# Forgetting attention: the softmax denominators are inverted on VectorE instead of ScalarE, one weight difference on GpSimd is issued later, and the slot tables of that layer are new

## The chip, the core and the metric

The kernel runs on one core of a Trainium2 chip. The core has TensorE (matmuls, PE in the profile), VectorE (DVE), ScalarE (ACT), GpSimd (POOL) and SyncE (SP, which issues the DMAs). The engines run on their own and meet through semaphores. The metric is the device time of one execution in microseconds. Before the change the median of 3 runs was 1505.12 us (1504.88 to 1507.04).

## The reference, cut to what matters

One inference step of a trunk of two layers on 512 new frames ("prompt") and 64 frames of a running stream ("sample"), 576 columns together. Each layer adds a mixer and then a gated feed-forward block. Layer 0 has differential attention. Layer 1 has the forgetting attention (FoX) that the change is about: 16 heads of 64, a bias made of summed log-forget values, and a softmax per frame.

```python
def _fox_attend(q, k, v, cq, ck, q_pos, k_pos):
    s = jnp.einsum('bqhd,bkhd->bhqk', q, k, preferred_element_type=jnp.float32) * (FOX_HEAD_DIM ** -0.5)
    s = s + jnp.transpose(cq, (0, 2, 1))[:, :, :, None] - jnp.transpose(ck, (0, 2, 1))[:, :, None, :]
    allowed = k_pos[None, :] <= q_pos[:, None]
    p = jax.nn.softmax(jnp.where(allowed[None, None], s, -jnp.inf), axis=-1)
    return jnp.einsum('bhqk,bkhd->bqhd', p.astype(v.dtype), v)

proj = h @ w_qkvf            # q, k, v and, in the last 16 columns, the forget gate
logf = jax.nn.log_sigmoid(proj[..., 3 * FOX_WIDTH:].astype(jnp.float32) + b_f.astype(jnp.float32))
xp = xp + _swiglu(_rmsnorm(xp, norm_ffn[i]), ffn_w_in[i], ffn_w_out[i])
```

All data are float32.

## The kernel before, in words

Activations lie transposed, features on the 128 partitions and the 576 frames along the row (`xT`). Every float32 factor is split into a rounded high part and the rest (`w_hi` and `w_lo`, `xh` and `xl`), and a product is three matmuls: high by high, high by low, low by high (line 572, `slice_`). The 576 columns go as two halves of 288. A weight unit of 128 x 1024 is loaded by SyncE into `w_raw`. ScalarE rounds it (`w_hi`, line 910), and GpSimd or VectorE subtracts (`w_lo`, lines 1284 and 1411).

The mixer of a layer runs over 8 groups of two heads (h = 0, 1). Time is cut into slots, 24 for a group: in each slot TensorE does one eighth of a projection unit (six matmuls of 288 columns) for group g and pieces of the attention of group g-1. Which piece stands in which slot is set by tables of numbers (`F_SCORE`, `F_VT`, `F_PVS`, `F_PVP` for TensorE; `F_MAX`, `F_SCALE_O`, `F_O_LO` for VectorE; `F_EXP`, `F_O_HI` for ScalarE, and others). Each engine runs its pieces in its own program order, and semaphores tie them together; the numbers fix only the order within an engine. After the groups, the output projection `wo` runs in 80 steps, among which the attention of the last group stands; a further set of tables (`WO_FOX_...`) places its residual adds and the preparation of the next norm.

The pieces of the attention of one group in the FoX layer: scores into PSUM tile `sps` (lines 637, 643, 645; ten jobs, called jobs 0 to 9 here), row maximum on VectorE (`nmax`, line 1484), exponential on ScalarE (`pr`, 1028), transposition on TensorE through the one PSUM tile `tps` (660), copy out as high part on ScalarE (`pth`, `pts`, 1050) and low part on VectorE (`ptl`, `pts`, 1522), then the product with v into the one PSUM bank `ops`: first the sample part (`pv_sample`, 696), which ScalarE copies out at once and VectorE sums (`osum`, 1531), then the prompt part (`pv_prompt`, 708). `transpose_v` (673, 674) puts v through `tps` and `ops`; `vh` and `vl` (1010, 1512) take it out.

v carries columns of ones, so that half of the partitions of `ops` and `osum` hold the softmax denominator. Before the change, for every head, ScalarE takes the logarithm of the sample denominators (line 1065), the logarithm of the prompt denominators (1071) and exp(-x) of both (1073) into `rec`; VectorE multiplies prompt (1538) and sample (1539). The first of these frees `ops` (semaphore `o_scaled`), for which `pv_sample` and `transpose_v` wait. Then ScalarE rounds the result to `oh` (1083) and VectorE takes `ol` (1545).

At the start of the FoX layer, TensorE does the first unit, then waits for `f_hi` and `f_lo`, the split weights of the forget gate, before the first matmul of the gate's projection (line 786). `f_raw` is loaded when the last matmul of layer 0 is done. GpSimd's queue has at this place: the last `w_lo` of layer 0, `f_lo` (1295), then memsets of `vh`, `vl`, and twice `kb` (1299 to 1303), and small ones (1305 to 1309). The memsets of `vh` and `vl` wait for `acc_done`, the last add of the squares for the norm on VectorE (1378).

Of the kernel before, what the change touches and what calls it, by code (L numbers as in the profile page):

```python
# [20 lines left out]
G = 8  # L21
# [19 lines left out]
WO_FOX_HI_AT, WO_FOX_SQ_AT = (50, 50, 53, 53, 53, 55, 58, 69), (52, 52, 52, 57, 60, 60, 62, 70)  # L41
WO_FOX_LO_AT, WO_FOX_SUM_AT = (51, 57, 57, 61, 62, 62, 64, 67), (50, 57, 57, 58, 62, 64, 67, 69)
WO_FOX_RES_AT = (7, 12, 19, 29, 35, 47, 47, 48, 50, 50, 52, 57, 58, 63)
WO_FOX_SPLIT_AT = (1, 12, 18, 24, 31, 45, 48, 55)
# [31 lines left out]
F_PVS, F_TAKE_S, F_SUM_S = (7, 17), (8, 19), (7, 19)
F_PVP, F_SCALE_O, F_O_HI, F_O_LO = (15, 25), (16, 25), (17, 25), (17, 28)
F_LN_S, F_RECIP = (10, 21), (15, 25)
F_K, F_Q, F_V = (9, 17, 24)
F_K_HI, F_K_LO, F_AUG = (11, 21), (14, 22), (17, 21)  # L80
# [59 lines left out]
def encoder(nc, w_units, w_forget, x_in, small, cst, cst16, rope_tab, k_past, v_past, f_past,  # L140
# [3 lines left out]
    with ExitStack() as ctx:  # L144
# [3 lines left out]
        def sem(name):  # L148
            return ctx.enter_context(nc.semaphore(name))
# [204 lines left out]
        den_logs = sem("den_logs")  # L354
# [542 lines left out]
        def _(act):  # L897
# [378 lines left out]
        def _(pool):  # L1276
# [15 lines left out]
            def fox_layer():  # L1292

                pool.wait_ge(f_hi_done, 1)
                nc.gpsimd.tensor_tensor(f_lo[:], f_raw[:], f_hi[:].bitcast(F32), ALU.subtract).then_inc(f_lo_done, 1)
# [8 lines left out]
                pool.wait_ge(fox_set, 6)  # L1304
                nc.gpsimd.memset(kf[:, T:TQ], 0.0).then_inc(fox_set, 1)
# [52 lines left out]
        def _(dve):  # L1358
# [527 lines left out]
```

## Time and profile before

| | |
|---|---|
| time, median of 3 runs | 1505.12 us |
| the profiled execution | 1505.12 us, of it 1503.3 us span |
| mean granted TensorE clock | 0.995 of full |
| PE busy | 1464.5 us (97%) |
| DVE busy | 601.3 us (40%) |
| ACT busy | 609.9 us (41%) |
| POOL busy | 433.6 us (29%) |
| FoX layer, mixer | about 730 to 1040 us |

The span is the time between the first and the last instruction in the trace. Starts are in us from the span's start. A row of the timeline gives start, duration, engine, line, operation and tiles; in brackets, how long the engine stood idle before and whom it waited for. TensorE's matmuls are pipelined: two that start 0.13 us apart are each shown with about 0.3 us, so its busy time says only that it never stood empty.

### The profile page before, as it was taken

The page shows a single profiled execution, that of the slowest core. Times are in us where ns is not written, and L with a number is a line of the kernel's source. Part 1 is how long each engine was busy: PE and PEld are TensorE (multiplying, and loading weights), DVE is VectorE, ACT ScalarE, POOL GpSimd, SP SyncE. Part 2 cuts the span into 40 slices and gives each one's busy share as a digit, 9 for nine tenths or more (in the row PEclk, how much of TensorE's full clock was granted, in tenths as well). Part 3 has the DMA queues.
Part 4 walks back from the last instruction along what each step waited for, and adds up shares of the span by engine and source line. Part 5 has one row for each costly group of instructions (what it writes and reads, how often), then busy time and mean ns, then how long its engine had stood idle before and what let it go on. Part 6 is the DMA issues. An engine that isn't in the chain of part 4 may idle for free.

```text
span 1503.3 us, 28200 instructions
## 1 busy us (share of the span) xinstructions
PE 1464.5 (97%) x10911; PEld 1420.3 (94%) x10911; DVE 601.3 (40%) x1041; ACT 609.9 (41%) x1036; POOL 433.6 (29%) x216
## 2 busy tenths in 40 slices
PE   6999999999999999999999999999999999999996
PEld 6899999999999999999989998999999999999996
DVE  7788777441111111111366667663511111111112
ACT  4566666442222222222346766663522222222211
POOL 2000001344444444333400000003444444443431
PEclk9999999999999999999999999999999999999998
DMA  5433333222222222222332343322222222222222
GB/s 177 134 90 106 103 107 92 71 71 84 84 84 75 79 83 81 92 77 78 105 113 85 94 113 94 96 83 71 71 84 84 84 79 78 80 81 90 78 85 79
DMA packets 47592, 135.04 MB, mean 90 GB/s; under 512 B 6480, under 2 KB 11088, under 8 KB 47520
## 3 DMA queue, kind: packets, MB, share of 16 engines
q1 hardware_dynamic: 47520, 134.06, 29.1%
q8 instruction: 48, 0.79, 0.2%
q14 instruction: 24, 0.20, 0.0%
HBM read 111.22 MB, written 11.83 MB: 82 GB/s over the span
## 4 chain that ended last, share of the span: by engine, by line
PE 88%; DVE 4%; ACT 4%; issue 2%; DMA 1%; POOL 0%; SPq 0%; ACTq 0%; DVEq 0%
PE ps L572 77%; PE ops L708 3%; PE tps L660 2%; PE sps L619 2%; PE ops L696 1%; ACT w_hi L910 1%; DVE ol L1545 1%; PE sps L637 1%; DVE xl L1739 1%; PE sps L622 1%; DVE w_lo L1411 1%; PE sps L643 1%; DVE nmax L1484 1%; PE ops L715 0%; ACT qa L985 0%
## 5 line engine op out<-in xcount | busy, mean ns | idle before, releaser
L1284 POOL TENSOR_TENSOR w_lo<-w_raw,w_hi 128x1024 fp32r<-128x1024 f32 (+1 forms) x153 | 359.2, 2348 | 1040.4 <-ACT w_hi L910 1040.4
L572 PE MATMUL ps<-xh,w_hi 128*128 128x288 f32 x2176 | 480.6, 302 | 17.5 <-DVE xl L1739 10.7
L572 PE MATMUL ps<-xh,w_lo 128*128 128x288 f32 x2176 | 467.1, 296 | 0.0
L572 PE MATMUL ps<-xl,w_hi 128*128 128x288 f32 x2176 | 466.7, 296 | 0.0
L910 ACT ACTIVATE w_hi<-w_raw 128x1024 fp32r<-128x1024 f32 (+1 forms) x200 | 208.3, 1042 | 452.4 <-PE ps L572 449.8
L572 PEld LDWEIGHTS ps<-xh,w_hi 128*128 128x128 f32 x2176 | 348.9, 190 | 19.9 <-issue 19.3
L572 PEld LDWEIGHTS ps<-xh,w_lo 128*128 128x128 f32 x2176 | 351.3, 189 | 0.0
L572 PEld LDWEIGHTS ps<-xl,w_hi 128*128 128x128 f32 x2176 | 351.2, 189 | 0.0
L572 PE MATMUL ps<-hh,w_hi 128*128 128x288 f32 x704 | 150.3, 294 | 0.0
L572 PE MATMUL ps<-hh,w_lo 128*128 128x288 f32 x704 | 150.1, 294 | 0.0
L572 PE MATMUL ps<-hl,w_hi 128*128 128x288 f32 x704 | 149.6, 293 | 0.0
L1399 DVE TENSOR_TENSOR uf<-ps,rs 128x576 f32<-128x576 f32 x44 | 33.3, 758 | 232.8 <-PE ps L572 232.8
L1776 DVE TENSOR_TENSOR hl<-hf,hh 128x576 f32 (+1 forms) x44 | 33.4, 758 | 228.6 <-ACT hh L1251 228.6
L1393 DVE TENSOR_TENSOR xT<-ps,xT 128x576 f32<-128x576 f32 (+1 forms) x44 | 33.2, 755 | 224.6 <-PE ps L572 224.3
L572 PEld LDWEIGHTS ps<-hl,w_hi 128*128 128x128 f32 x704 | 112.9, 187 | 0.0
L572 PEld LDWEIGHTS ps<-hh,w_hi 128*128 128x128 f32 x704 | 112.8, 188 | 0.0
L572 PEld LDWEIGHTS ps<-hh,w_lo 128*128 128x128 f32 x704 | 112.4, 188 | 0.0
L1251 ACT ACTIVATE hh<-hf 128x576 f32 (+1 forms) x44 | 30.2, 686 | 178.4 <-POOL hf L1338 178.4
L1484 DVE TENSOR_REDUCE nmax<-sps 128x1 f32<-128x384 f32 (+3 forms) x160 | 74.3, 498 | 44.3 <-PE sps L645 23.7
L1522 DVE TENSOR_TENSOR ptl<-tps,pth 128x512 fp32r<-128x512 f32 (+1 forms) x96 | 47.0, 490 | 59.3 <-ACT pth L1050 58.9
L1338 POOL TENSOR_TENSOR hf<-sg,uf 128x576 f32<-128x576 f32 x44 | 62.8, 1427 | 0.0
L1050 ACT ACTIVATE pth<-tps 128x512 fp32r<-128x512 f32 (+1 forms) x96 | 41.8, 435 | 44.9 <-PE tps L660 43.8
(183 smaller groups left out, 1657.4 us busy)
## 6 DMA issues: line engine op xcount, KB each, us to landing
w_raw<-w_units SPq DMA_DIRECT2D x184, 512.0 KB, 3.5
w_raw<-w_units SPq DMA_DIRECT2D x16, 384.0 KB, 3.0
qsw<-qsin SPq DMA_DIRECT2D x64, 72.0 KB, 2.0
ka<-ka SPq DMA_DIRECT2D x16, 224.0 KB, 5.2
xT<-x_in SPq DMA_DIRECT2D x8, 288.0 KB, 5.1
dk_out<-kf SPq DMA_DIRECT2D x8, 288.0 KB, 2.5
dv_out<-vf SPq DMA_DIRECT2D x8, 288.0 KB, 2.2
fk_out<-kf SPq DMA_DIRECT2D x8, 288.0 KB, 2.2
```

Of the source, the lines that this page charges most:

```text
L572: mm = nc.tensor.matmul(out[:, half, :], w[:, k, :], rhs[:, kt, half * HALF:(half + 1) * HALF], start=start and w is w_hi[slot] and rhs is ...
L708: mm = nc.tensor.matmul(ops[:, P * j:SEQ], w, p[:, j, P * j:SEQ], start=j == 0 and v is hi and p is pth, stop=j == 3 and v is lo)
L910: nc.scalar.activation(w_hi[slot][:, 0:kts, :], w_raw[slot][:, 0:kts, :], ACT.Copy).then_inc(w_hi_done, 1)
L1050: nc.scalar.activation(dst, src, ACT.Copy).then_inc(pt_hi, 1)
L1251: nc.scalar.activation(at(hh, jt), hf[:], ACT.Copy).then_inc(hh_done, 1)
L1284: nc.gpsimd.tensor_tensor(w_lo[slot][:, 0:kts, :], w_raw[slot][:, 0:kts, :], w_hi[slot][:, 0:kts, :].bitcast(F32), ALU.subtract).then_inc( ...
L1338: nc.gpsimd.tensor_tensor(hf[:], sg[:], uf[:], ALU.mult).then_inc(hf_done, 1)
L1393: tt(halves(at(xT, k)), proj(n.c % 2), halves(at(xT, k)), ALU.add).then_inc(ps_read, 1)
L1399: tt(halves(dst), proj(n.c % 2), halves(scale), ALU.mult).then_inc(ps_read, 1)
L1484: nc.vector.tensor_reduce(nmax[:, slot:slot + 1], sps[:, jj % 2, 0:width(i)], AX_X, ALU.max, negate=True).then_inc(max_done, 1)
L1522: tt(dst, src, hi.bitcast(F32), ALU.subtract).then_inc(pt_lo, 1)
L1776: tt(at(hl, jt), hf[:], at(hh, jt).bitcast(F32), ALU.subtract).then_inc(hl_done, 1)
```

## The change

For the FoX layer alone, VectorE's own reciprocal takes the place of logarithm and exponential. `scale_sample` and `scale_prompt` are new on VectorE; `log_sample` and `recip` on ScalarE and the semaphore `den_logs` are gone. On GpSimd, `f_lo` is issued behind the four large memsets. The tables have new numbers.

```diff
-F_SCORE, F_MAX, F_EXP = (3, 4, 5, 7, 7, 13, 13, 15, 18, 18), (1, 5, 5, 9, 9, 12, 14, 15, 18, 18), ...
+F_SCORE, F_MAX, F_EXP = (2, 5, 5, 7, 7, 13, 13, 15, 18, 18), (1, 5, 5, 9, 10, 14, 14, 15, 18, 20), ...
-F_VT, F_TAKE_V, F_V_LO = (4, 1, 4)
+F_VT, F_TAKE_V, F_V_LO = (3, 2, 4)
...
-            def log_sample(a, h):
-
-                r, o, i = slice(64 * h, 64 * h + 64), slice(64 - 64 * h, 128 - 64 * h), 2 * a + h
-                act.wait_ge(os_summed, G + i + 1)
-                if a > 0:
-                    act.wait_ge(op_lo, i - 1)
-                nc.scalar.activation(rec[r, SEQ:T], osum[o, :], ACT.Ln).then_inc(den_logs, 1)
-
-            def recip(a, h):
-
-                r, o, i = slice(64 * h, 64 * h + 64), slice(64 - 64 * h, 128 - 64 * h), 2 * a + h
-                act.wait_ge(pvp_done, G + i + 1)
-                nc.scalar.activation(rec[r, 0:SEQ], ops[o, :], ACT.Ln).then_inc(den_logs, 1)
-                act.wait_ge(den_logs, 2 * i + 2)
-                nc.scalar.activation(rec[r, :], rec[r, :], ACT.Exp, scale=-1.0).then_inc(rec_done, 1)
...
             def fox_layer():
 
-                pool.wait_ge(f_hi_done, 1)
-                nc.gpsimd.tensor_tensor(f_lo[:], f_raw[:], f_hi[:].bitcast(F32), ALU.subtract).then_inc(f_lo_done, 1)
                 pool.wait_ge(w_used, U_LAYER)
                 pool.wait_ge(acc_done, 3 * KT)
                 for tile, value in ((vh2[:, :, 1:3, :], 1.0), (vl2[:, :, 1:3, :], 0.0)):
...
                 pool.wait_ge(fox_set, 6)
+                pool.wait_ge(f_hi_done, 1)
+                nc.gpsimd.tensor_tensor(f_lo[:], f_raw[:], f_hi[:].bitcast(F32), ALU.subtract).then_inc(f_lo_done, 1)
                 nc.gpsimd.memset(kf[:, T:TQ], 0.0).then_inc(fox_set, 1)
...
-            def scale_o(a, h):
-
-                r, i = slice(64 * h, 64 * h + 64), 2 * a + h
-                dve.wait_ge(rec_done, i + 1)
+            def scale_sample(a, h):
+
+                r, o, i = slice(64 * h, 64 * h + 64), slice(64 - 64 * h, 128 - 64 * h), 2 * a + h
+                dve.wait_ge(os_summed, G + i + 1)
+                if a > 0:
+                    dve.wait_ge(op_lo, i - 1)
+                nc.vector.reciprocal(rec[r, SEQ:T], osum[o, :]).then_inc(rec_done, 1)
+                dve.wait_ge(rec_done, 2 * i + 1)
+                tt(rec[r, SEQ:T], osum[r, :], rec[r, SEQ:T], ALU.mult).then_inc(os_scaled, 1)
+
+            def scale_prompt(a, h):
+
+                r, o, i = slice(64 * h, 64 * h + 64), slice(64 - 64 * h, 128 - 64 * h), 2 * a + h
+                dve.wait_ge(pvp_done, G + i + 1)
+                if a > 0:
+                    dve.wait_ge(op_lo, i - 1)
+                nc.vector.reciprocal(rec[r, 0:SEQ], ops[o, :]).then_inc(rec_done, 1)
+                dve.wait_ge(rec_done, 2 * i + 2)
                 tt(rec[r, 0:SEQ], ops[r, :], rec[r, 0:SEQ], ALU.mult).then_inc(o_scaled, 1)
-                tt(rec[r, SEQ:T], osum[r, :], rec[r, SEQ:T], ALU.mult).then_inc(os_scaled, 1)
```

The other tables move in the same way, most entries by one or two slots; all of them belong to the FoX layer (line numbers fall by 2 to 22 in the changed file).

GpSimd's queue at the start of the FoX layer, before the change:

```order
L1295 TENSOR_TENSOR f_lo<-f_raw,f_hi 128x1024
L1299 MEMSET vh_84 128x7x128
L1299 MEMSET vl_85 128x7x128
L1301 MEMSET kb 64x896
L1303 MEMSET kb 64x896
L1305 MEMSET kf 128x64
```

With the change, GpSimd's queue at that place:

```order
L1275 MEMSET vh_84 128x7x128
L1275 MEMSET vl_85 128x7x128
L1277 MEMSET kb 64x896
L1279 MEMSET kb 64x896
L1282 TENSOR_TENSOR f_lo<-f_raw,f_hi 128x1024
L1283 MEMSET kf 128x64
```

The difference `f_lo` moved behind the four large memsets, and so behind their wait for `acc_done`.

VectorE's queue from the end of one group's projection of v to the low part of v, for groups in the middle of the layer, before the change:

```order
L1399 TENSOR_TENSOR vf<-ps,rs 128x576
L1538 TENSOR_TENSOR rec<-ops,rec 64x512
L1539 TENSOR_TENSOR rec<-osum,rec 64x64
L1484 TENSOR_REDUCE nmax<-sps 128x1
L1411 TENSOR_TENSOR w_lo<-w_raw,w_hi 128x1024
L1545 TENSOR_TENSOR ol<-rec,oh 64x576
L1512 TENSOR_TENSOR vl_85<-tps,vh_84 128x4x2x64
```

With the change, VectorE's queue at that place:

```order
L1377 TENSOR_TENSOR vf<-ps,rs 128x576
L1526 RECIPROCAL rec<-ops 64x512
L1528 TENSOR_TENSOR rec<-ops,rec 64x512
L1462 TENSOR_REDUCE nmax<-sps 128x1
L1534 TENSOR_TENSOR ol<-rec,oh 64x576
L1389 TENSOR_TENSOR w_lo<-w_raw,w_hi 128x1024
L1490 TENSOR_TENSOR vl_85<-tps,vh_84 128x4x2x64
```

The sample's product left this place (it now stands with its own reciprocal right behind `osum`), and the reciprocal of 512 columns came in ahead of the product that frees `ops`.

TensorE's queue at the same place, from score job 0 (384 columns) to score job 2 (384 columns), before the change; the rows on `ps` are the projection's:

```order
L645 MATMUL sps<-csth 128x128
L572 MATMUL ps<-xh,w_hi 128x288 x2
L572 MATMUL ps<-xl,w_hi 128x288 x2
L572 MATMUL ps<-xh,w_lo 128x288 x2
L673 MATMUL tps<-cstf,vf 128x128 x4
L674 MATMUL ops<-cstf,vf 128x128
L637 MATMUL sps<-ka,qa_79 128x512
L643 MATMUL sps<-kb,qb_81 128x512
L645 MATMUL sps<-csth 128x128
L572 MATMUL ps<-xh,w_hi 128x288 x2
L572 MATMUL ps<-xl,w_hi 128x288 x2
L572 MATMUL ps<-xh,w_lo 128x288 x2
```

With the change, TensorE's queue at that place, here from the transposition of v on (job 0 stands one slot of projection ahead of it):

```order
L671 MATMUL tps<-cstf,vf 128x128 x4
L672 MATMUL ops<-cstf,vf 128x128
L570 MATMUL ps<-xh,w_hi 128x288 x2
L570 MATMUL ps<-xl,w_hi 128x288 x2
L570 MATMUL ps<-xh,w_lo 128x288 x2
L570 MATMUL ps<-xh,w_hi 128x288 x2
L570 MATMUL ps<-xl,w_hi 128x288 x2
L570 MATMUL ps<-xh,w_lo 128x288 x2
L635 MATMUL sps<-ka,qa_79 128x512
L641 MATMUL sps<-kb,qb_81 128x512
L643 MATMUL sps<-csth 128x128
```

Score job 0 and the transposition of v come one slot of projection earlier, and score job 1 (512 columns) one slot later.

## Rows read from the trace of the kernel before

**Rows 1.** The page: busy time (share of the span) and instructions of each engine.
```profile
PE 1464.5 (97%) x10911; PEld 1420.3 (94%) x10911; DVE 601.3 (40%) x1041; ACT 609.9 (41%) x1036; POOL 433.6 (29%) x216
```
**Rows 2.** A stretch, its length, busy PE, PEld, DVE, ACT, POOL, clock, DMA, GB/s.
```profile
765.00:1000.00 235.00, 229.57 (x1695) 214.29 (x1696) 161.38 (x289) 156.88 (x298) 1.54 (x1) 1.00 0.35 101
```
**Rows 3.** Waits, 765 to 1040: who for whom, total us, times, longest.
```profile
ACT rec L1071 <- PE ops L708: 34.4, 16, 2.7
...
PE tps L660 <- DVE vl L1512: 2.0, 6, 0.4
...
PE ops L708 <- DVE ptl L1522: 1.8, 7, 0.3
```
**Rows 4.** Timeline of GpSimd, start of the FoX layer.
```profile
735.58 2.55 POOL L1295 TENSOR_TENSOR f_lo<-f_raw,f_hi 128x1024 fp32r<-128x1024 f32 x1 [0.97 <-ACT f_hi L1182]
738.07 0.84 POOL L1299 MEMSET vh<- 128x896 f32 x1
...
741.54 0.16 POOL L1305 MEMSET kf<- 128x64 f32 x1
```
**Rows 5.** Timeline of VectorE, the last add of squares of layer 0.
```profile
735.15 0.75 DVE L1378 TENSOR_TENSOR acc<-acc,sqt 128x576 f32<-128x576 f32 x1
```
**Rows 6.** Timeline of TensorE, end of the first unit, first gate matmuls.
```profile
736.67 0.42 PE L572 MATMUL ps<-xl,w_hi 128*128 128x288 f32 x2
736.93 0.43 PE L572 MATMUL ps<-xh,w_lo 128*128 128x288 f32 x2
738.27 0.50 PE L786 MATMUL sps<-xh,f_hi 128*128 128x288 f32 x2 [0.91 <-POOL f_lo L1295]
```
**Rows 7.** Timeline of TensorE near the kernel's start.
```profile
17.90 0.82 PE L572 MATMUL ps<-xh,w_hi 128*128 128x288 f32 x2 [2.51 <-DVE xl L1739]
```
**Rows 8.** That stretch, columns as in rows 2; 0.50 is the granted clock.
```profile
17.36:20.77 3.41, 2.87 (x12) 2.90 (x13) 3.41 (x6) 0.00 (x0) 0.00 (x0) 0.50 0.48 154
```
**Rows 9.** Timeline of TensorE, first score job of the layer.
```profile
769.59 0.44 PE L643 MATMUL sps<-kb,qb 128*128 128x384 f32 x1 [1.00 <-DMA qb<-qa]
```
**Rows 10.** Instructions on `rec`: count, ns min/median/max, first and last start.
```profile
L1071 ACT ACTIVATE rec<-ops x16: 589/592/595, 786.9 to 1032.2; 64x512 f32<-64x512 f32 x16
L1073 ACT ACTIVATE rec<-rec x16: 681/684/687, 787.5 to 1032.8; 64x576 f32<-64x576 f32 x16
L1538 DVE TENSOR_TENSOR rec<-ops,rec x16: 670/684/695, 788.8 to 1033.5; 64x512 f32<-64x512 f32 x16
L1539 DVE TENSOR_TENSOR rec<-osum,rec x16: 206/211/218, 789.4 to 1034.1; 64x64 f32<-64x64 f32 x16
```
**Rows 11.** Instructions on `rden`: a reciprocal of one column.
```profile
L1498 DVE RECIPROCAL rden<-den x40: 152/154/165, 45.9 to 268.8; 128x1 f32<-128x1 f32 x40
```
**Rows 12.** VectorE by group: busy us, mean ns, idle before.
```profile
L1702 DVE TENSOR_SCALAR own_row<-own_row 128x1 f32<-128x1 f32 x1 | 0.2, 153 | 0.0
```
**Rows 13.** Timeline of TensorE, second head of a group.
```profile
900.01 0.28 PE L708 MATMUL ops<-pth,vl 128*128 128x128 f32 x1
...
903.03 0.60 PE L673 MATMUL tps<-cstf,vf 128*128 128x128 f32 x4
...
905.90 0.55 PE L660 MATMUL tps<-cstf,pr 128*128 128x128 f32 x3 [0.35 <-DVE vl L1512]
```
**Rows 14.** Timeline of VectorE beside it.
```profile
901.66 0.69 DVE L1538 TENSOR_TENSOR rec<-ops,rec 64x512 f32<-64x512 f32 x1 [1.65 <-ACT rec L1073]
...
902.52 0.56 DVE L1484 TENSOR_REDUCE nmax<-sps 128x1 f32<-128x384 f32 x1
...
905.15 0.69 DVE L1512 TENSOR_TENSOR vl<-tps,vh 128x512 fp32r<-128x512 f32 x1
```
**Rows 15.** Timeline of TensorE, first head of the same group.
```profile
886.24 0.27 PE L708 MATMUL ops<-pth,vl 128*128 128x128 f32 x1
...
888.85 0.66 PE L660 MATMUL tps<-cstf,pr 128*128 128x128 f32 x4
```
**Rows 16.** Timeline of VectorE beside it.
```profile
888.25 0.36 DVE L1522 TENSOR_TENSOR pts<-tps,pts 128x192 fp32r<-128x192 f32 x1 [0.67 <-ACT pts L1050]
```

More of the change, by code:

```diff
@@ L40 @@
 WO_END = [max(q for q, s in enumerate(WO_STEPS) if s[0] == j) for j in range(WO_RUNS)]
[L41 to L44, printed above, removed]
+WO_FOX_HI_AT, WO_FOX_SQ_AT = (50, 50, 52, 53, 53, 56, 58, 69), (52, 52, 52, 58, 60, 60, 62, 70)
+WO_FOX_LO_AT, WO_FOX_SUM_AT = (51, 57, 57, 61, 62, 62, 64, 67), (50, 57, 57, 59, 62, 64, 67, 67)
+WO_FOX_RES_AT = (7, 12, 19, 28, 35, 41, 47, 48, 50, 50, 52, 55, 58, 63)
+WO_FOX_SPLIT_AT = (1, 10, 17, 24, 31, 45, 49, 55)
 WO_HI_AT, WO_SQ_AT = (49, 50, 51, 53, 53, 56, 58, 69), (50, 50, 54, 57, 60, 61, 61, 71)
@@ L70 @@
 D_SPLIT = 1
-F_SCORE, F_MAX, F_EXP = (3, 4, 5, 7, 7, 13, 13, 15, 18, 18), (1, 5, 5, 9, 9, 12, 14, 15, 18, 18), (1, 5, 6, 9, 9, 14, 15, 15, 18, 19)
+F_SCORE, F_MAX, F_EXP = (2, 5, 5, 7, 7, 13, 13, 15, 18, 18), (1, 5, 5, 9, 10, 14, 14, 15, 18, 20), (1, 5, 6, 9, 9, 14, 14, 15, 18, 21)
 F_TURN, F_TAKE_P, F_P_LO = (5, 7, 9, 11, 13, 15, 17, 18, 21, 24), (5, 7, 9, 11, 13, 15, 16, 18, 21, 23), (6, 7, 9, 11, 12, 15, 16, 18, 21, 22)
-F_VT, F_TAKE_V, F_V_LO = (4, 1, 4)
[L76 to L80, printed above, removed]
+F_VT, F_TAKE_V, F_V_LO = (3, 2, 4)
+F_PVS, F_TAKE_S, F_SUM_S = (7, 17), (8, 19), (9, 18)
+F_PVP, F_SCALE_O, F_O_HI, F_O_LO = (15, 25), (15, 25), (16, 25), (17, 26)
+F_K, F_Q, F_V = (8, 17, 24)
+F_K_HI, F_K_LO, F_AUG = (11, 21), (13, 22), (17, 21)
 F_Q_HI, F_Q_LO = (20, 21)
 F_W_LO, F_SPLIT = (3, 1)
-F_DUP_K, F_DUP_Q = (15, 23), 21
-F_GATE_1, F_GATE_2, F_GATE_ACT = (9, 19, 13)
+F_DUP_K, F_DUP_Q = (13, 23), 21
+F_GATE_1, F_GATE_2, F_GATE_ACT = (9, 17, 13)
 NORM0_AT = 3
@@ L353, in encoder @@
         fox_set = sem("fox_set")
-        den_logs = sem("den_logs")
         rec_done = sem("rec_done")
@@ L1161, in fox_attention @@
                     for h in range(2):
-                        if s == F_RECIP[h]:
-                            recip(a, h)
                         if s == F_O_HI[h]:
@@ L1176, in fox_attention @@
                             take_o_sample(FOX, n, h)
-                        if s == F_LN_S[h]:
-                            log_sample(a, h)
             def fox_layer():
@@ L1528, in o_sum @@
                     dve.wait_ge(ol_done, val(a))
-                if L == FOX and some(a * 2 + h):
-                    dve.wait_ge(os_scaled, val(a * 2 + h))
                 tt(og[:, SEQ:T] if L == DIFF else osum[:], os2[:, 0:NEW], os2[:, NEW:2 * NEW], ALU.add
                    ).then_inc(os_summed, 1)
-            def scale_o(a, h):
-                r, i = slice(64 * h, 64 * h + 64), 2 * a + h
-                dve.wait_ge(rec_done, i + 1)
+            def scale_sample(a, h):
[13 more added lines that the diff above has]
+                dve.wait_ge(rec_done, 2 * i + 2)
                 tt(rec[r, 0:SEQ], ops[r, :], rec[r, 0:SEQ], ALU.mult).then_inc(o_scaled, 1)
-                tt(rec[r, SEQ:T], osum[r, :], rec[r, SEQ:T], ALU.mult).then_inc(os_scaled, 1)
             def fox_o_lo(a, h):
@@ L1625, in fox_attention @@
                         if s == F_SCALE_O[h]:
-                            scale_o(a, h)
+                            scale_prompt(a, h)
                         if s == F_O_LO[h]:
@@ L1639, in fox_attention @@
                             o_sum(FOX, n, h)
+                            scale_sample(a, h)
             def fox_layer():
```

## The prediction

> **What bounds the kernel now.** I read the page first: TensorE is busy for 1464.5 of 1503.3 us, VectorE and ScalarE for some 600 each [rows 1]. So work taken from ScalarE or given to VectorE costs or gains nothing by itself; only what makes TensorE stand, or stand less, moves the end. The busy times by stretch say how much there is to win where the change acts: from 765 to 1000 TensorE is busy 229.57 of 235 us, so 5.4 us at most, while VectorE is busy 161.38, or 69% [rows 2]. The waits of that stretch show what TensorE stands for: 2.0 us for the low part of v in six places, 1.8 us for the last low part of p in seven; no row has it waiting for `rec` [rows 3]. Then the timelines of the two places where the order changes, for slack on each side.
>
> **The sum is made** against the profiled execution, 1505.12 us (1503.3 span, 1.8 around it), which is also the median.
>
> **f_lo behind the memsets: +3.8 us.** Before, GpSimd takes `f_lo` at 735.58 for 2.55 us, to 738.13, and TensorE, which ran out of work 0.91 us earlier, goes on at 738.27, 0.14 after it [rows 4, 6]. Now the four large memsets stand ahead. They took 741.54 - 738.07 = 3.47 us from the first start to the end of the fourth [rows 4], and the first waits for the last add of squares, which ends at 735.15 + 0.75 = 735.90 [rows 5]. `f_lo` then starts at 739.37, ends at 741.92, and TensorE goes on at 742.06 instead of 738.27. The matmuls behind it all wait in TensorE's queue, and nothing covers it. The small memsets, which the first keys need, stand behind both in either order and start at 741.9 instead of 741.54; the first keys only come once the norm's scale is there, and that is late by the full 3.8. Bounds: 3.3 (memsets that start at once as `f_hi` comes, 735.4) to 4.2 us.
>
> **What that idle time does to TensorE's clock: +1.4 us.** TensorE would stand for 0.91 + 3.79 = 4.7 us. The trace has one idle time of that kind: after 2.51 us [rows 7], the granted clock was 0.50 (1.2 of 2.4 GHz) until 20.77, and the 2.87 us of matmuls in it [rows 8] would have taken half, a loss of 1.4. After the 0.91 us at 737 the clock stayed. Bounds 0 and 2.9 (twice that stretch); I take 1.4, as the nearest idle time on record was shorter and was followed by it.
>
> **First score job one slot earlier: +0.8 us.** In the first group TensorE already waits 1.00 us for the DMA copies into `qb` [rows 9], which hang on ScalarE's `qa` and on nothing that moves. It arrives one slot of projection earlier, six matmuls at 0.13 us (two started 0.26 us apart [rows 6]), 0.8 us. That work follows later, the wait grows by 0.8. In later groups it has not waited for them.
>
> **The reciprocal.** Removed from ScalarE for each of 16 heads are 0.59 and 0.68 us and a short logarithm; the products of 0.68 and 0.21 us stay on VectorE [rows 10]. Added to VectorE are a reciprocal of 64x512 and one of 64x64. The trace has none wider than one column: 154 ns, beside 153 ns for a scalar multiply of one column [rows 11, 12]. Lower bound: one pass, as the product has it, 0.68 and 0.21 us. Upper bound: several passes for every column, priced below as a rival. I take the lower, as it is the row that has the same shape and source and as the one-column reciprocal shows no excess; a second pass of one column would add only 1 ns, eight add 7, so the row is evidence, not proof. That is 16 x 0.89 = 14 us more on VectorE, of 73.6 idle in rows 2.
>
> **Second head and v: -2.0 us.** The prompt product ends at 900.29 [rows 13]; logarithm, exponential and product took until 901.66 + 0.69 = 902.35 [rows 14]. Now reciprocal and product follow each other, 1.4 us, and the bank is free at 901.75. `transpose_v` moves from 903.03 to 902.2 and finds it free with 0.5 in hand. `vl`, which started at 905.15 and ended at 905.84, comes 0.6 to 0.8 us earlier, since its input and the work ahead of it do. TensorE waited 0.35 us for it at 905.90 [rows 13]. Six such waits, 2.0 us in all [rows 3], go. What is late next there is the exponential of job 0, about as late as `vl` was free, so no more is won.
>
> **First head: 0.** VectorE now waits at the head of its queue for the product that ends at 886.51 [rows 15], then takes 1.4 us to 887.9, the row maximum of 0.56 [rows 14] to 888.45, and the low part of the sample's p of 0.36 [rows 16] to 888.8. TensorE wants that one at 888.85 [rows 15]. Just in time. Queued behind: maxima and low parts of later jobs, for which TensorE is later still. Bounds 0 and, should ScalarE's copy be late too, 0.5 x 8 = 4 us.
>
> **Last low part of p: 0.** The 1.8 us of waits [rows 3] hang on ScalarE, which is relieved of a logarithm just ahead and gets one exponential there instead. Bounds -1.8 and +3.5 (0.5 in each of seven groups).
>
> The tables for the output projection cost nothing: what they place is VectorE's and ScalarE's work beside a full TensorE.
>
> Sum: 3.8 + 1.4 + 0.8 - 2.0 = 4.0, hence 1509.1 us. About 0.2%, 3 us, is what a measurement of this kernel can tell from no change, so faster is below 1502.1 and slower above 1508.1.
>
> **Rival 1, eight passes for a column.** From 64 to 512 columns the product grows by (684 - 211) / 448 = 1.06 ns a column, with 0.14 us fixed [rows 10]. Eight passes: 0.14 + 512 x 8.45 ns = 4.5 us, and 0.7 for the sample. After the second head the bank is free at 900.29 + 4.5 + 0.7 = 905.5, wanted at 902.2: 3.3 us. After the first head `pts` is done at 886.51 + 4.5 + 0.7 + 0.56 + 0.36 = 892.6, wanted at 888.85: 3.8 us. Some 3.5 x 16 = 56 us, and idle times of that length may halve the clock behind them, up to 1.4 x 16 = 22. VectorE gets 14 x 5.2 = 72 us (14 of the 16 heads) in a stretch where it has 73.6 [rows 2]. With half of the clock's part 67 us: 1576. For it: only a wide reciprocal can refute it, and the trace has none. Against: rows 11. The skill's repeat count, named above, is this rival's rule.
>
> **Rival 2, waits move to VectorE.** ScalarE stood 34.4 us, 2.15 each time, for the prompt product [rows 3]; that waiting is now at the head of VectorE's queue, where maxima and low parts stand behind it. It decides once it delays what TensorE wants by more than the slack of 0.05 (first head). At 0.5 us a head, 8 more: 1517. Against: VectorE already stood 1.65 us at this very place [rows 14].
>
> **Rival 3, not slower: the attention gives back what f_lo costs.** The clock stays (-1.4) and the last low part of p comes in time (-1.8): 1505.9. For it: ScalarE has 16 x 1.27 = 20 us less [rows 10]. It needs both; from 1.0 us on it is within 0.2%.
>
> **Rival 4, faster: the bank `ops`.** Since matmul ends are modelled, waits for the bank could lie hidden in busy time. It is free 0.6 us earlier 16 times: -9.6, 1499.5. It decides above 0.44 us a head (7.0 of 16). Against: no wait for `rec` in any row, and `transpose_v` found the bank free for 0.7 us.
>
> **Numbers.** Forecast 1509.1, own range 1506.5 to 1512: 0.52. Rival 1: 0.17. Rival 2 (1512 to 1522): 0.13. Rival 3 (1504 to 1506.5): 0.15. Rival 4: 0.03. The range leaves out rivals 1 and 4, 0.20: 1504 to 1522. Slower: rivals 1 and 2 and seven tenths of the forecast's own range, 0.30 + 0.37 = 0.67. Faster 0.03. Same 0.30.
>
> **What would show it.** Step f_lo: GpSimd's `f_lo` starting near 739.4 and TensorE waiting some 4.7 us for it. Clock: a stretch of 0.50 right behind. First score: the wait for `qb` at 1.8 us. Reciprocal: 0.68 us for 64x512 on VectorE; 4.5 is rival 1. Second head: no wait for `vl`. First head: no wait of TensorE for `pts` near 889. The prediction is wrong if TensorE's idle time from 765 to 1000 grows beyond some 8 us, or if the wait for `f_lo` is under 3.

## The result, and the profile after

The changed kernel takes 1572.4 us (median of 4 runs, 1566.4 to 1574.3) against 1505.0 us before, a ratio of 1.0438 (95% interval 1.0409 to 1.0468). The forecast of 1509.1 us and its range up to 1522 missed. What came is rival 1's case: a reciprocal that takes several times as long for each column as a product does.

The profiled execution took 1574.79 us, with a span of 1572.8. The page of the changed kernel, busy time by engine (answers to [rows 1]) and the granted clock of TensorE in 40 slices:

```profile
PE 1492.7 (95%) x10911; PEld 1446.0 (92%) x10911; DVE 665.7 (42%) x1073; ACT 587.1 (37%) x988; POOL 433.9 (28%) x216
...
PEclk9999999999999999999999999989999999999998
```

VectorE has 64 us more, ScalarE 23 less, and neither is anywhere near full over the whole span. TensorE, which has the same 10911 matmuls, is busy for 28 us more. More busy time for the same matmuls points to a slower clock, though the row of the clock in tenths shows only two 8s, and the last of them stands in the row of the kernel before as well.

The instructions on `rec` in the changed kernel (count, ns min/median/max; they answer to [rows 10]):

```profile
L1516 DVE RECIPROCAL rec<-osum x16: 546/548/548, 790.7 to 1093.9; 64x64 f32<-64x64 f32 x16
L1518 DVE TENSOR_TENSOR rec<-osum,rec x16: 217/221/224, 791.3 to 1094.5; 64x64 f32<-64x64 f32 x16
L1526 DVE RECIPROCAL rec<-ops x16: 3350/3355/3360, 797.5 to 1100.5; 64x512 f32<-64x512 f32 x16
L1528 DVE TENSOR_TENSOR rec<-ops,rec x16: 682/689/696, 800.9 to 1103.9; 64x512 f32<-64x512 f32 x16
```

The reciprocal of 512 columns takes 3.36 us, where the forecast had put 0.68. Between 64 and 512 columns it grows by (3355 - 548) / 448 = 6.27 ns a column, six times the product's 1.05.

Whom TensorE waited for in the changed kernel, total us, times, longest (answers to [rows 3]):

```profile
PE tps L658 <- DVE pts L1500: 20.7, 8, 2.6
PE tps L671 <- DVE rec L1528: 15.0, 7, 2.1
...
PE sps L784 <- POOL f_lo L1282: 4.8, 1, 4.8
...
PE ops L706 <- DVE ptl L1500: 2.9, 5, 0.6
```

The first two rows are new. They are the two places that rival 1 named: the low part of the sample's p behind the first head's reciprocal, and the transposition of v that wants the bank `ops` back behind the second head's. In the timeline of TensorE and then of VectorE, one group of the changed kernel:

```profile
883.88 0.86 PE L658 MATMUL tps<-cstf,pr 128*128 128x128 f32 x4 [2.59 <-DVE pts L1500]
...
901.36 1.09 PE L671 MATMUL tps<-cstf,vf 128*128 128x128 f32 x4 [2.13 <-DVE rec L1528]
```
```profile
897.14 3.35 DVE L1526 RECIPROCAL rec<-ops 64x512 f32<-64x512 f32 x1 [0.33 <-PE ops L706]
900.52 0.69 DVE L1528 TENSOR_TENSOR rec<-ops,rec 64x512 f32<-64x512 f32 x1
```

The slack read before the change, with the measured duration put in, gives these waits: second head 3.36 + 0.7 against 1.9 from the bank's last matmul at 900.29 to 902.2, so 2.1; first head 3.36 + 0.7 + 0.56 + 0.36 against 2.34, so 2.6.

The clock has to be looked up in short stretches. Here are five of the 14 in which it was at 0.50 (1.2 of 2.4 GHz) between 740 and 1100 us, and the sum over all 14; columns as in [rows 2]:

```profile
744.18:751.01 6.83, 5.53 (x19) 4.97 (x20) 0.00 (x0) 0.36 (x1) 1.90 (x7) 0.50 0.01 2
...
884.13:887.54 3.41, 3.41 (x18) 3.41 (x16) 2.01 (x3) 2.84 (x4) 0.00 (x0) 0.50 0.00 0
901.20:904.61 3.41, 3.25 (x14) 3.28 (x15) 3.13 (x6) 2.33 (x5) 0.00 (x0) 0.50 0.00 0
925.09:928.50 3.41, 3.41 (x18) 3.32 (x17) 2.01 (x3) 2.74 (x4) 0.00 (x0) 0.50 0.00 0
942.16:945.57 3.41, 3.36 (x15) 3.39 (x16) 3.16 (x5) 2.33 (x5) 0.00 (x0) 0.50 0.00 0
...
sum 58.00, PE 55.95 PEld 54.95 DVE 34.42 ACT 35.75 POOL 3.96; mean PE 4.00 PEld 3.93 DVE 2.46 ACT 2.55 POOL 0.28
```

The first begins within the wait for `f_lo`, and each of the other four within 0.4 us of the end of one of the two waits. Of the 15 such waits 13 are followed by half clock; the two that end at 820.87 and 1065.86 are not, so it is the usual sequel and no certain one. All 14 stretches together have TensorE at work for 55.95 us, which at the full clock is half, 28 us less. The same 375 us stretch in the changed kernel and in the kernel before:

```profile
765.00:1140.00 375.00, 331.17 (x2275) 311.61 (x2273) 270.71 (x397) 171.82 (x311) 21.73 (x9) 0.93 0.26 76
```
```profile
765.00:1140.00 375.00, 367.33 (x2717) 348.86 (x2718) 212.38 (x370) 213.71 (x382) 54.82 (x25) 1.00 0.31 91
```

TensorE is idle for 43.8 us of it instead of 7.7 (375 less its busy time). So the 69.5 us of span are, to within 2 us:

| term | us |
|---|---|
| TensorE idle in the attention, 43.8 - 7.7 | 36.1 |
| half clock in the attention, (55.95 - 5.53) / 2 | 25.2 |
| wait for `f_lo`, 4.8 - 0.9 | 3.9 |
| half clock behind it, 5.53 / 2 | 2.8 |
| the first layer, not touched, longer in this execution (the first unit of the FoX layer ends at 740.7 instead of 737.4) | 3.3 |

Of the last term 2.4 us can be named: in this execution TensorE waits 1.81 us at 316.4, where it waits 1.14 us in the kernel before, and a stretch at half clock (317.5 to 320.9, TensorE busy throughout, so 1.7 us lost) follows, where the kernel before has none. The change touches nothing there.

The place of `f_lo`, timeline of GpSimd and then of TensorE in the changed kernel (answers to [rows 4, 6]):

```profile
739.49 0.85 POOL L1275 MEMSET vh<- 128x896 f32 x1 [1.43 <-DVE acc L1356]
...
742.99 2.34 POOL L1282 TENSOR_TENSOR f_lo<-f_raw,f_hi 128x1024 fp32r<-128x1024 f32 x1
```
```profile
740.25 0.42 PE L570 MATMUL ps<-xh,w_lo 128*128 128x288 f32 x2
745.48 0.82 PE L784 MATMUL sps<-xh,f_hi 128*128 128x288 f32 x2 [4.81 <-POOL f_lo L1282]
```

### The profile page after: what moved, and what is told of

The parts are those of the page before. It is cut to its first block, busy times and chain, and to the rows that moved or that the text cites. A ratio compares the mean times of both kernels' runs of the same rounds, so it can differ in the third digit from the quotient of the medians.

```text
span 1572.8 us, 28185 instructions
## 1 busy us (share of the span) xinstructions
PE 1492.7 (95%) x10911; PEld 1446.0 (92%) x10911; DVE 665.7 (42%) x1073; ACT 587.1 (37%) x988; POOL 433.9 (28%) x216
## 4 chain that ended last, share of the span: by engine, by line
PE 87%; DVE 7%; issue 2%; ACT 2%; POOL 1%; DMA 0%; SPq 0%; DVEq 0%; ACTq 0%; POOLq 0%
PE ps L570 74%; DVE rec L1526 3%; PE ops L706 3%; PE tps L658 2%; PE sps L617 2%; PE ops L694 1%; PE sps L635 1%; PE sps L641 1%; DVE rec L1528 1%; PE tps L671 1%; PE sps L620 1%; PE sps L784 1%; PE ops L713 0%; DVE w_lo L1389 0%; PE sps L590 0%
## 5 line engine op out<-in xcount | busy, mean ns | idle before, releaser
L570 PE MATMUL ps<-xh,w_hi 128*128 128x288 f32 x2176 | 487.0, 306 | 18.3 <-DVE xl L1729 11.5
L570 PE MATMUL ps<-xl,w_hi 128*128 128x288 f32 x2176 | 471.5, 299 | 0.0
L570 PEld LDWEIGHTS ps<-xh,w_hi 128*128 128x128 f32 x2176 | 354.2, 193 | 21.4 <-issue 20.1
L570 PEld LDWEIGHTS ps<-xl,w_hi 128*128 128x128 f32 x2176 | 356.3, 192 | 0.0
L570 PEld LDWEIGHTS ps<-xh,w_lo 128*128 128x128 f32 x2176 | 355.4, 191 | 0.0
L658 PE MATMUL tps<-cstf,pr 128*128 128x128 f32 x312 | 57.0, 285 | 20.9 <-DVE pts L1500 20.7
L1026 ACT ACTIVATE pr<-sps,nmax 128x384 f32<-128x384 f32 (+3 forms) x80 | 42.2, 538 | 59.1 <-DVE nmax L1462 58.6
```

Of the source, the lines that this page charges most:

```text
L570: mm = nc.tensor.matmul(out[:, half, :], w[:, k, :], rhs[:, kt, half * HALF:(half + 1) * HALF], start=start and w is w_hi[slot] and rhs is ...
L658: mm = nc.tensor.transpose(tps[:, b, :], pr[:, slot, P * b:P * b + P], ident)
L1026: nc.scalar.activation(pr[:, slot, 0:width(i)], sps[:, jj % 2, 0:width(i)], ACT.Exp, bias=nmax[:, slot:slot + 1]).then_inc(exp_done, 1)
```

## The experiments

**Is it the reciprocal's duration, or the tables and the wait at the head of VectorE's queue?** The changed kernel with copies (what the output then lacks is the division):

```diff
-                nc.vector.reciprocal(rec[r, SEQ:T], osum[o, :]).then_inc(rec_done, 1)
+                nc.vector.tensor_copy(rec[r, SEQ:T], osum[o, :]).then_inc(rec_done, 1)
...
-                nc.vector.reciprocal(rec[r, 0:SEQ], ops[o, :]).then_inc(rec_done, 1)
+                nc.vector.tensor_copy(rec[r, 0:SEQ], ops[o, :]).then_inc(rec_done, 1)
```

> The changed kernel with a plain copy in place of both reciprocals (the output is not a softmax then); order, waits and f_lo as changed. Theory R (the duration of the wide reciprocal, 3.36 us against 0.69 for a copy of the same shape, makes the loss): TensorE's waits for pts and for rec go, with them all half-clock stretches but the one or two at f_lo, and the time is what the prediction summed, 1508 to 1513 us. Rival T (the new tables, or the waiting for the prompt product at the head of VectorE's queue, make the loss): TensorE keeps waiting at both places and the time stays above 1540 us.

Measured: 1507.95 us (10 runs, 1506.95 to 1508.69), ratio 1.0018 (1.0009 to 1.0028). The kernel with copies, an instruction on `rec` and TensorE's waits:

```profile
L1526 DVE COPY rec<-ops x16: 683/690/695, 794.5 to 1035.3; 64x512 f32<-64x512 f32 x16
```
```profile
PE sps L784 <- POOL f_lo L1282: 4.7, 1, 4.7
...
PE ops L706 <- DVE ptl L1500: 2.1, 7, 0.3
```

Both waits of the reciprocal are gone, and so are the waits for `vl`. Two stretches of 3.4 us at half clock are left, one at `f_lo` (741.7) and one at 775.8, behind the first scores and three waits of 1.8, 0.8 and 1.0 us in the 7 us before it. With the order and the waits unchanged, 64.5 of the 67.4 us hang on 2.67 us more of one instruction, 16 times (42.7 us on VectorE, and 0.36 us on the sample's). Rival T and rival 2 fall as causes of the loss.

**Is the loss in proportion, or does it begin behind a slack?** The prompt denominators copied three times, each copy waiting for the one before:

```diff
-                nc.vector.tensor_copy(rec[r, 0:SEQ], ops[o, :]).then_inc(rec_done, 1)
+                for c in range(2):
+                    if 4 * a + 2 * h + c > 0:
+                        dve.wait_ge(copied, 4 * a + 2 * h + c)
+                    nc.vector.tensor_copy(rec[r, 0:SEQ], ops[o, :]).then_inc(copied, 1)
+                dve.wait_ge(copied, 4 * a + 2 * h + 2)
+                nc.vector.tensor_copy(rec[r, 0:SEQ], ops[o, :]).then_inc(rec_done, 1)
```

> As the kernel with copies, but the prompt denominators are copied three times, one after the other, some 2.2 us in place of 0.7 or 3.36 (the output is not a softmax then). Theory R with the slack read from the profile before: second head 2.2 + 0.7 us against 1.9 of slack, wait 0.9; first head 2.2 + 0.7 + 0.9 against 2.35, wait 1.4; together 2.3 us in each of 8 groups, 18 us on top of the kernel with copies, and few half-clock stretches since no wait is as long as 2 us: 1527 to 1532 us. Rival P (loss in proportion to the reciprocal's duration, no slack): 0.56 of the way from the kernel with copies to the changed one, 1543 to 1548 us.

Measured: 1529.1 us (4 runs, 1528.4 to 1529.8). The waits of TensorE in this kernel:

```profile
PE tps L659 <- DVE pts L1501: 11.0, 8, 1.4
PE tps L672 <- DVE rec L1534: 6.4, 7, 0.9
```

The waits are 1.4 and 0.9 us each, as worked out from the slack of the kernel before, and 17.4 us together, of 21.1 us over the kernel with copies. None of these waits was followed by a stretch at half clock: the execution has two from 740 us on, at 741.8 and 775.9, where the kernel with copies has them too. From here to the real reciprocal VectorE's instruction grows by some 1.2 us, while the time grows by 43.3 us, 2.7 for each of the 16 heads. The waits are 18.3 us of it (35.7 - 17.4), 1.1 a head; the rest is the clock, once the waits are 2.1 and 2.6 us long.

**What sets the duration of the reciprocal?** Pairs of reciprocal and copy behind the last instruction of the kernel before:

```diff
+            for src, rows_, cols in PROBES:
+                r = slice(0, rows_)
+                s = xT[r, 0, 0:cols] if src == "sbuf" else ops[r, 0:cols]
+                for what in (nc.vector.reciprocal, nc.vector.tensor_copy):
+                    if n:
+                        dve.wait_ge(probed, n)
+                    what(rec[r, 0:cols], s).then_inc(probed, 1)
+                    n += 1
```

> The kernel before, with pairs of reciprocal and copy on VectorE behind its last instruction, one after the other: 128x1, 128x64, 128x256, 128x512 and 64x512 from SBUF, 128x512 and 64x512 from PSUM. Theory S (a fixed 0.15 us and 6.27 ns for each column, whatever the source and the count of partitions): 128x512 takes 3.35 us from either memory, 128x64 takes 0.55, and 128x1 0.15 to 0.16. Rival M (PSUM as the source, or half the partitions, makes it slow): 128x512 from SBUF takes under 2 us.

VectorE's groups in this kernel: busy us, mean ns, idle before (`xT` is in SBUF, `ops` in PSUM):

```profile
L1800 DVE RECIPROCAL rec<-ops 128x512 f32<-128x512 f32 x1 | 3.4, 3358 | 0.0
L1800 DVE RECIPROCAL rec<-xT 128x512 f32<-128x512 f32 x1 | 3.4, 3352 | 0.0
...
L1800 DVE RECIPROCAL rec<-xT 64x512 f32<-64x512 f32 x1 | 3.3, 3345 | 0.0
L1800 DVE RECIPROCAL rec<-xT 128x256 f32<-128x256 f32 x1 | 1.8, 1753 | 0.0
...
L1800 DVE RECIPROCAL rec<-xT 128x64 f32<-128x64 f32 x1 | 0.6, 553 | 0.0
L1800 DVE COPY rec<-xT 128x512 f32<-128x512 f32 x1 | 0.4, 426 | 0.0
...
L1800 DVE RECIPROCAL rec<-xT 128x1 f32<-128x1 f32 x1 | 0.2, 157 | 0.0
L1800 DVE COPY rec<-xT 128x1 f32<-128x1 f32 x1 | 0.2, 154 | 0.0
```

The reciprocal takes 6.25 ns a column ((3352 - 553) / 448) on 0.15 us, whatever the memory and the count of partitions; rival M falls. From SBUF the copy of 512 columns is eight times faster (426 ns). At one column they differ by 3 ns.

**What does f_lo's place cost alone?**

```diff
-                pool.wait_ge(f_hi_done, 1)
-                nc.gpsimd.tensor_tensor(f_lo[:], f_raw[:], f_hi[:].bitcast(F32), ALU.subtract).then_inc(f_lo_done, 1)
                 pool.wait_ge(w_used, U_LAYER)
...
                 pool.wait_ge(fox_set, 6)
+                pool.wait_ge(f_hi_done, 1)
+                nc.gpsimd.tensor_tensor(f_lo[:], f_raw[:], f_hi[:].bitcast(F32), ALU.subtract).then_inc(f_lo_done, 1)
```

> The kernel before with one edit: f_lo is issued behind the four large memsets on GpSimd. Theory F (this edit alone costs what the two profiles show at the place): TensorE waits 4.8 us for f_lo instead of 0.9, so +3.9 us, and the granted clock is half right behind it for one stretch (+1.4) or two (+2.8): 1510.3 to 1511.8 us. Rival N (the idle time is taken up later, since TensorE has waits further on): 1505 to 1507 us.

Measured: 1510.6 us (5 runs, 1510.3 to 1512.0) against 1504.9, ratio 1.0037 (1.0022 to 1.0051). The stretch at half clock at the end of the wait and behind it in this kernel, and the wait:

```profile
742.10:748.90 6.80, 4.91 (x17) 4.39 (x17) 0.00 (x0) 0.00 (x0) 2.49 (x7) 0.50 0.10 40
```
```profile
743.99 0.82 PE L786 MATMUL sps<-xh,f_hi 128*128 128x288 f32 x2 [4.81 <-POOL f_lo L1304]
```

Theory F holds, with the longer stretch at half clock: 3.9 + 4.91 / 2 = 6.4, and 5.7 measured. In the other direction, the changed kernel with `f_lo` put back (the same edit reversed):

> The changed kernel with f_lo back ahead of the memsets. Theory F: 3.9 us and the clock's 1.4 to 2.8 less than the changed kernel's 1572.4: 1565.7 to 1567.1 us. Rival N (taken up by the waits that follow): as the changed kernel, 1571 to 1574 us.

Measured: 1568.7 us (4 runs, 1566.2 to 1569.1), 3.7 less than the changed kernel and above the 1565.7 to 1567.1 that theory F had expected. The wait comes back (1.0 us for `f_lo` in its profile), the clock's part does not. The granted clock of each execution says the same: 0.9760 on average here, 0.9768 in five executions of the changed kernel. It is a share of the span, so 0.001 is some 1.5 us, and in sum the clock gave nothing back. Its profiled execution, at 1566.2 us the fastest of the four, has a stretch of half clock at 766.3 us, behind a wait of 1.8 us, that the changed kernel lacks; it would account for 1.6 us. Why such a stretch comes in one execution and not in another stays open.

**Is the clock's part due to TensorE being idle?** In the kernel with only `f_lo` moved, matmuls that nobody reads fill the wait:

```diff
                 if L == FOX:
+                    for _ in range(BUSY):
+                        nc.tensor.matmul(sps[:, 0, 0:P], ones, ident, start=True, stop=True)
                     pe.wait_ge(f_hi_done, 1)
```

> As the kernel with f_lo behind the memsets alone, but TensorE does 18 matmuls of 128 columns that nothing uses, about 4 us of work, while it waits for f_lo. Theory C (idle time of TensorE, not the late weights, takes the clock): the same start of the gate's first matmul, no half clock behind it, and 1.4 to 2.8 us less than without the extra matmuls: 1508.9 us. Rival D (the clock falls for another reason): the half-clock stretch stays and the time is the same or longer.

Measured: 1508.6 us (9 runs, 1508.1 to 1511.3), 2.0 less. The stretch from the first gate matmul on in this kernel, its clock column at 1.00, and the wait that is left:

```profile
743.00:750.00 7.00, 6.82 (x48) 6.64 (x49) 0.83 (x2) 3.44 (x5) 0.78 (x7) 1.00 0.10 38
```
```profile
743.18 0.50 PE L789 MATMUL sps<-xh,f_hi 128*128 128x288 f32 x2 [0.81 <-POOL f_lo L1307]
```

The weights are as late as before, the clock does not fall there, and the time is 2.0 us shorter, or 2.5 if each is taken against the kernel before as measured beside it, 1504.9 and 1505.3 (theory C: 1.4 to 2.8). More work for TensorE made the kernel faster. The granted clock of all executions bears it out: 0.9950 on average here, 0.9934 without the extra matmuls. The profile does have one stretch of half clock later, at 770.8, behind a wait of 1.8 us.

**What do the tables do alone?** The kernel before with the new tables, denominators still on ScalarE (the product of the first head keeps its old slot):

```diff
-F_SCORE, F_MAX, F_EXP = (3, 4, 5, ...), (1, 5, 5, 9, 9, 12, 14, 15, 18, 18), (1, 5, 6, 9, 9, 14, 15, 15, 18, 19)
+F_SCORE, F_MAX, F_EXP = (2, 5, 5, ...), (1, 5, 5, 9, 10, 14, 14, 15, 18, 20), (1, 5, 6, 9, 9, 14, 14, 15, 18, 21)
...
-F_LN_S, F_RECIP = (10, 21), (15, 25)
+F_LN_S, F_RECIP = (10, 20), (15, 25)
```

> The kernel before, denominators on ScalarE, f_lo first, but with the new slot tables (the sample's logarithm in slots 10 and 20). Prediction's steps for them: first score job earlier +0.8 us, v's transposition earlier -2.0 us: 1503.8 us. Rival T (the tables were made for the other engine's share and cost here): above 1508 us.

Measured: 1512.4 us (4 runs, 1509.6 to 1513.6), ratio 1.0048 (1.0031 to 1.0065). My figure was wrong; rival T holds. TensorE's largest new wait in this kernel (before: [rows 3]):

```profile
PE ops L708 <- DVE ptl L1522: 5.3, 7, 0.8
```

That is 3.5 us more, the upper bound that the prediction gave for "last low part of p". A likely reason, not tested by itself, is that with the logarithm still on ScalarE the late exponential of job 9 stands ahead of the copy. The waits for `vl` left the list, but the starts show what took their place (the kernel with v earlier, below, has the same): v's transposition starts 0.25 us late in seven groups, 1.8 us in all. This profile is of the fastest execution (1509.6 us); the granted clock of the four averages 0.9932 against 0.9945 of the kernel before measured beside it, which is 1.9 of the 7 us. And the other way, the changed kernel with the tables of before and `f_lo` first:

```diff
-F_VT, F_TAKE_V, F_V_LO = (3, 2, 4)
+F_VT, F_TAKE_V, F_V_LO = (4, 1, 4)
...
-F_PVP, F_SCALE_O, F_O_HI, F_O_LO = (15, 25), (15, 25), (16, 25), (17, 26)
+F_PVP, F_SCALE_O, F_O_HI, F_O_LO = (15, 25), (15, 25), (17, 25), (17, 28)
```

> The changed kernel with the tables of before and f_lo first: the reciprocals on VectorE alone. Theory R: the price is the instruction's, so the two heads of each group cost TensorE about what they do in the changed kernel, 1560 to 1572 us. Rival T (the new tables spread the loss or cause it): outside of that, below 1550 us if they cause it, above 1580 us if they soften it.

Measured: 1555.4 us (4 runs, 1551.2 to 1555.8), between both expectations. TensorE's waits in this kernel:

```profile
PE tps L658 <- DVE pts L1500: 20.7, 8, 2.6
...
PE tps L671 <- DVE rec L1528: 9.5, 7, 1.4
PE tps L658 <- DVE vl L1490: 4.3, 6, 0.7
```

The first head's wait is the same to the tenth. The second head's is 1.4 instead of 2.1 us, since v's transposition comes a slot later. The clock was at half in 8 stretches from 760 to 1100 us, 37.6 us in all, instead of 15 and 54.6 us. At full use that is 8.5 us of the 13.3 between this kernel and the one with `f_lo` put back, more than the 4 us that TensorE is idle longer there. None of the seven waits of 1.4 us was followed by half clock, and seven of the eight of 2.6 us were. So the reciprocal on VectorE alone costs 50 us, and the tables made for a cheap one 13 more.

**Can part of the change be kept?** Only v's transposition and the first scores a slot earlier:

```diff
-F_SCORE, F_MAX, F_EXP = (3, 4, 5, 7, 7, 13, 13, 15, 18, 18), ...
+F_SCORE, F_MAX, F_EXP = (2, 5, 5, 7, 7, 13, 13, 15, 18, 18), ...
-F_VT, F_TAKE_V, F_V_LO = (4, 1, 4)
+F_VT, F_TAKE_V, F_V_LO = (3, 2, 4)
```

> The kernel before with four numbers changed: TensorE's first score job and its transposition of v one slot earlier, score job 1 later, ScalarE's copy of v one slot later; the entries for exponentials and the rest stay. Theory E (what the new tables gain is the six waits for vl, 2.0 us, less 0.8 at the first scores, and what they lose is the late exponential of job 9): 1503.5 to 1505 us, no wait for vl, 1.8 us in all for ptl. Rival G (any such shift costs): above 1508 us.

Measured: 1508.7 us (11 runs, 1505.8 to 1510.2), ratio 1.0018 (1.0009 to 1.0027). My figure was wrong again. The waits for `vl` are gone from the list, and nothing in the list took their place. TensorE and then VectorE in this kernel:

```profile
905.65 0.43 PE L572 MATMUL ps<-xh,w_lo 128*128 128x288 f32 x2
906.17 0.63 PE L673 MATMUL tps<-cstf,vf 128*128 128x128 f32 x4
```
```profile
905.33 0.69 DVE L1538 TENSOR_TENSOR rec<-ops,rec 64x512 f32<-64x512 f32 x1 [1.66 <-ACT rec L1073]
```

Two matmuls at 0.13 us start at 905.65, so the transposition could start at 905.92. It starts at 906.17, just behind the product that frees the bank at 906.02. That is a wait of 0.25 us, in seven of the eight groups 1.8 us, and the trace does not call it one, because the modelled end of the last matmul covers it. With ScalarE's two passes the bank comes back too late for the earlier slot. The waits for `vl` are not quite gone either: the transposition behind the scores starts 0.27 us after the last score matmul instead of 0.07, in six places, where it was 0.57 in the kernel before. So the 3.0 us that these waits cost by the starts are paid again as 1.8 and 1.2, and 0.8 comes on top at the first scores. The rest is in the clock: it averages 0.9935 in these 11 executions and 0.9949 in 27 of the kernel before, which is about 2 us. The profile has one stretch of half clock, at 772.0, that the profile of the kernel before lacks.

`f_lo` on VectorE instead of GpSimd, in the kernel before and with the edit above:

```diff
             def fox_layer():
+                dve.wait_ge(f_hi_done, 1)
+                tt(f_lo[:], f_raw[:], f_hi[:].bitcast(F32), ALU.subtract).then_inc(f_lo_done, 1)
                 dve.wait_ge(r_ready, 3)
...
-                pool.wait_ge(f_hi_done, 1)
-                nc.gpsimd.tensor_tensor(f_lo[:], f_raw[:], f_hi[:].bitcast(F32), ALU.subtract).then_inc(f_lo_done, 1)
```

> The kernel before with f_lo taken by VectorE, which stands idle there from 735.9 to 742.7, instead of GpSimd. It takes 1.22 us there (w_lo of the same shape) and ends near 737.1, before TensorE wants it at 737.4: the wait of 0.9 us goes, 1504.1 us. Rival: the copy of rs or the next w_lo on VectorE come late, 1505 us or more.

> Both edits: v and the first scores earlier, f_lo on VectorE. Sum of the two, 1502.5 to 1504 us, if they don't meet.

Measured: 1505.3 us (11 runs), ratio 0.9996 (0.9987 to 1.0005), no difference that can be told; and 1507.4 us (11 runs), ratio 1.0014 (1.0005 to 1.0023). Both expectations missed (1504.1, and 1502.5 to 1504). The wait of 0.9 us for `f_lo` did go in both, but both profiles have a stretch of half clock, at 767.9 and at 771.3, that the profile of the kernel before lacks. No version beat the kernel before.

## Why the prediction was wrong, by its own steps

**The reciprocal: the step that failed.** I took the lower bound, 0.68 us, on the strength of a one-column row; it is 3.36 us. The text said itself that eight passes would add only 7 ns there. Six add 5, and the 40 instances of that row spread over 13 ns [rows 11]. A row that can't tell the cases apart was made to carry a choice worth 60 us.
**Rival 1: right mechanism and places, terms off in both directions.** It came to 1576 us against 1572.4. The reciprocal was put at 4.5 us and is 3.36, so the waits were 36 us and not 56. The clock's part was put at 11 us (up to 22) and is 25. The two errors, 20 too much and 14 too little, largely cancel, so that 1576 lies so near is in part luck. The slack on which it rested held to 0.1 us at both heads and at two durations.

**f_lo, +3.8:** the wait was forecast as 4.7 us and is 4.7 or 4.8 in all four kernels with that edit in which nothing fills it. **The clock behind it, +1.4:** too small by half for the changed kernel (2.8) and the kernel with that edit alone (2.5), right in the kernel with copies (1.4). **First score job, +0.8:** the wait for `qb` stayed at 1.0 in the changed kernel, and 0.8 us stood as idle without a named cause one matmul earlier, in the changed kernel and in all others with the new slot but one; the sum is right, the row was not.

**Second head, -2.0, and last low part of p, 0:** shown in the kernel with copies, the case that they were worked out for. It has no wait for `vl`, and 2.1 us for `ptl`. Its span is 2.0 us above the one before, while its `f_lo` and its two half-clock stretches alone take 3.8 + 3.1 us, so the rest is 4.9 us shorter; I had 1.2. Of the 4.9, 1.2 lie behind the attention: up to its last product with v the kernel with copies is 3.2 us behind, at the end 2.0, and the profile of the kernel before has a wait of 1.4 us at 1072.1 that the other has not. The attention gave some 3.9. Most of that is the wait for `vl`, mis-sized by its row: by the starts it is 0.5 us and not 0.35, since without it the matmul starts 0.07 us after the one ahead. In six places that is 3.0 us and not 2.0. With the 0.8 lost at the first scores another 1.7 us were gained, and of these 0.6 stand at the sample's product with v, which starts 0.11 us after the matmul ahead in eight places and 0.03 with copies. A short wait for the bank is possible there and not shown, and the last 1.1 us stay open. The two kernels at this place, the kernel before first:

```profile
905.32 0.23 PE L645 MATMUL sps<-csth 128*128 128x128 bf16 x1
905.90 0.55 PE L660 MATMUL tps<-cstf,pr 128*128 128x128 f32 x3 [0.35 <-DVE vl L1512]
```
```profile
910.79 0.23 PE L643 MATMUL sps<-csth 128*128 128x128 bf16 x1
910.85 0.50 PE L658 MATMUL tps<-cstf,pr 128*128 128x128 f32 x3
```

Rival 4's hidden waits for the bank were not there to be won at v's transposition: in the kernel before it starts 0.14 us after the matmul ahead in every group, as it does in the kernel with copies at the full clock. **First head, 0:** held; no wait for `pts` with a copy.

**Rival 2** (the wait at the head of VectorE's queue) cost nothing that can be seen. **The tables "cost nothing":** untrue as soon as the denominators are not cheap on VectorE; they cost 7 us with ScalarE's two passes and 13 with the real reciprocal, which I had not put into any bound.

## What to carry to other kernels

Where a change brings a shape of an instruction that the trace has only at one column, the spread of that row against the difference to be told decides whether it is evidence; if it is not, both cases belong in the range, whatever is likeliest. Price an instruction on a path with slack by slack: find how long the next engine can do without it at each place, and only what exceeds that counts. And in this kernel, which TensorE bounds, waits of two microseconds and more were paid for nearly twice, 36 us as waits and 25 as clock, while 15 waits of 0.9 to 1.4 us cost no clock. When an edit that looks free costs two or three microseconds, compare the granted clock of the executions and the distances between matmul starts, not the list of waits alone.

## What the runs showed of the hardware

- VectorE's float32 reciprocal takes 0.15 us and 6.25 ns a column, the same from SBUF and PSUM and on 64 and 128 partitions: 3.35 us for 512 columns, where logarithm and exponential on ScalarE took 0.59 + 0.68 [rows 10].
- Waits of TensorE of 2.1 and 2.6 us were mostly followed by stretches of 3.4 or 6.8 us at half clock (13 of 15 in the changed kernel); waits of 1.4 and 0.9 us at the same places never were. In between it varies: behind the wait of 1.8 us that every profile has between 765 and 776 us the clock fell at once in some executions (at 766.3 in the changed kernel with `f_lo` put back) and not in that of the kernel before. Matmuls that nobody reads, put into a wait of 4.8 us, kept the clock up.
- A wait of TensorE of 0.25 us can be missing from the list of waits, and one of 0.5 us can stand there as 0.35, since matmul ends are modelled; the distances between starts show them.
